# A decoder layer on eight cores: new order of work at four places, and two weight folds moved from VectorE to ScalarE

### What does this kernel compute?

```python
h = x                                          # (2, 8192, 1024) float32
z = rms_norm(h, n_pre_mix) @ w_in              # zu, zv, xr, gr: 512 columns each
y_g = gelu(zu) * (tril(w_s) @ layer_norm(gelu(zv)) + b_s)       # gmlp, chunks of 128 rows
xc = causal_dwconv(xr, conv_w, conv_b)                          # RG-LRU, 4 taps
a = exp(-8 * sigmoid(xc @ w_a + b_a) * softplus(-lam))
hr = scan(a, sqrt(1 - a * a) * sigmoid(xc @ w_x + b_x) * xc)    # h_t = a_t h_(t-1) + b_t
y = concat(rms_norm(y_g), rms_norm(gelu(gr) * hr)) @ w_out
h = h + rms_norm(y, n_post_mix)
h = h + rms_norm(attention(rms_norm(h, n_pre_x), rms_norm(mem, n_mem)), n_post_x)   # 256 memory rows
h = h + rms_norm((silu(g @ w_gate) * (g @ w_up)) @ w_down, n_post_ffn)              # g = rms_norm(h, n_pre_ffn)
```

### What was edited?

1. Start: the staged half of `w_in` for the branch comes in two column halves instead of two row halves, and is folded in 16 instructions of 256 columns; the first projection waits for the first 8. In step -1, ScalarE's convolution start goes ahead of the second tile's norm, the cast of the third tile goes behind the first cast of `xc`, VectorE's second eviction goes ahead of the second tile's square, and `busy` is left out.
2. Step 12 (`N_PRE`): the square and the sum of tile 14 go behind the gmlp's product and the first gate projection.
3. Tail of the mixing stage: on each engine the last tile's decay, clamp and gain go ahead of work on the output projection; one eviction is cut in two halves around the gain, and the norms of units 3 to 7 change places.
4. SwiGLU: the square of a result half comes ahead of its eviction and has a semaphore of its own, the residual add is done half by half, and each half is stored as soon as it is added.
5. The folds of `w_u` and `w_v` (8 instructions of 128x512 each) move from VectorE's list, after the scans of steps 1 and 3, to ScalarE's, after the second tanh and the evictions of keys in those steps.

A few semaphore counts change with it (not shown).

```diff
@@ -355,8 +355,8 @@
...
                 e.dma_start(out=xf[0][:, 4 * q:4 * q + 4, :], in_=colblk(xsT, 0, NT)[:, 4 * q:4 * q + 4, :]).then_inc(l_xf[q], 16)
-            e.dma_start(out=wxs[:, 0:4, :], in_=rows(w_in_d[:, 1024:1536])[:, 0:4, :]).then_inc(c_wxs, 16)
-            e.dma_start(out=wxs[:, 4:8, :], in_=rows(w_in_d[:, 1024:1536])[:, 4:8, :]).then_inc(c_wx2, 16)
+            e.dma_start(out=wxs[:, :, 0:256], in_=rows(w_in_d[:, 1024:1280])).then_inc(c_wxs, 16)
+            e.dma_start(out=wxs[:, :, 256:512], in_=rows(w_in_d[:, 1280:1536])).then_inc(c_wx2, 16)
             e.dma_start(out=browf[0:1, :], in_=brow_d).then_inc(c_brow, 16)
@@ -402,14 +402,16 @@
...
             for t in range(NFT):
-                e.wait_ge(f_po, 2 * (t + 1))
-                e.dma_start(out=colblk(outT, t, NF), in_=h2t[t % 2]).then_inc(f_o[t % 2], 16)
+                for hf in range(2):
+                    e.wait_ge(f_po, 2 * t + hf + 1)
+                    e.dma_start(out=colblk(outT, t, NF)[:, 4 * hf:4 * hf + 4, :],
+                                in_=h2t[t % 2][:, 4 * hf:4 * hf + 4, :]).then_inc(f_o[t % 2], 16)
                 if t + 2 < NFT:
-                    e.wait_ge(f_o[t % 2], 16 * (t // 2 + 1))
+                    e.wait_ge(f_o[t % 2], 32 * (t // 2 + 1))
                     e.wait_ge(h2s[t % 2], 16 * (t // 2 + 2))
                     e.dma_start(out=h2t[t % 2], in_=colblk(h1d, t + 2, NF)).then_inc(f_x[t % 2], 16)
-            e.wait_ge(f_o[0], 16 * (NFT // 2))
-            e.wait_ge(f_o[1], 16 * (NFT // 2))
+            e.wait_ge(f_o[0], 32 * (NFT // 2))
+            e.wait_ge(f_o[1], 32 * (NFT // 2))
@@ -557,7 +559,7 @@
...
             def gate_in(t, h):
-                e.wait_ge(c_wf, 16)
+                e.wait_ge(c_wf, 24)
                 single(0, l_gev, 2 * (t - N_PRE) + h + 1)
@@ -672,6 +674,7 @@
...
             project(0, 0)
+            e.wait_ge(c_wf, 16)
             for t in range(-1, NS - 1):
@@ -692,7 +695,7 @@
...
                     g_uv(2 * j1 + 1)
-                if 0 <= t < NS - 2:
+                if 0 <= t < NS - 2 and t != N_PRE:
                     stat(t + 2)
@@ -702,6 +705,8 @@
...
                     gate_in(t + 1, 0)
+                if t == N_PRE:
+                    stat(t + 2)
                 if i:
@@ -710,16 +715,16 @@
...
                     project(t + 2, 0)
-                if i is None:
+                if i is None and t >= 0:
                     busy(16)
...
                     project(t + 2, 0)
-                if i is None:
+                if i is None and t >= 0:
                     busy(12)
-                else:
+                if i is not None:
                     o_out(2 * i, 0)
@@ -729,7 +734,7 @@
...
                     k_values(kv(t) - 2)
-                if i is None and kv(t) is None:
+                if i is None and kv(t) is None and t >= 0:
                     busy(12)
@@ -823,17 +828,17 @@
...
             o_ystat(2)
+            o_out(4, 0)
             o_pstat(3)
-            o_out(4, 0)
             o_out(4, 1)
             o_out(5, 0)
+            o_ystat(3)
             o_pstat(4)
             o_out(5, 1)
-            o_ystat(3)
+            o_out(6, 0)
+            o_pstat(5)
             e.wait_ge(l_ln, NS)
             a_pre(0)
-            o_pstat(5)
-            o_out(6, 0)
             o_out(6, 1)
@@ -939,12 +944,12 @@
...
                     if p == 1 and t:
-                        f_stat(fsq, f_ev, 2 * t)
+                        f_stat(fsq, f_ys, 2 * t)
                 f_down(t, 0)
...
                 f_down(t, 1)
-            f_stat(fsq, f_ev, 2 * NFT)
+            f_stat(fsq, f_ys, 2 * NFT)
@@ -1088,7 +1093,7 @@
...
-            def o_evac(n):
+            def o_evac(n, halves=(0, 1)):
                 if n >= 3:
@@ -1097,7 +1102,7 @@
...
                     e.wait_ge(l_gp, 2 * (NS - N_PRE))
-                for u in range(2):
+                for u in halves:
                     p = lpair("Y", n, u)
@@ -1117,6 +1122,12 @@
...
+            def fold(dst, stage, ready, done):
+
+                e.wait_ge(ready, 16)
+                for k in range(KC):
+                    A(dst[:, k, :], stage[:, k, :], AF.Identity, scale=V(k)).then_inc(done, 1)
+
             def cast_x(t, q):
@@ -1129,7 +1140,6 @@
...
             cast_x(1, 1)
-            rstd(1)
             for t in range(-1, NS - 1):
@@ -1147,8 +1157,7 @@
...
                 if t == -1:
-                    cast_x(2, 0)
-                    cast_x(2, 1)
+                    rstd(1)
                 if t == 1:
@@ -1165,6 +1174,9 @@
...
                 cast(t + 1, 0)
+                if t == -1:
+                    cast_x(2, 0)
+                    cast_x(2, 1)
                 if j2 is not None:
@@ -1175,14 +1187,18 @@
...
                 if t == NS - 2:
+                    decay(NS - 1)
                     o_ysq(2)
...
                     k_evac(kv(t))
+                if t == 1:
+                    e.wait_ge(l_xc, 6)
+                    fold(w_u, wus, c_wus, c_fu)
+                if t == 3:
+                    fold(w_v, wus, c_wvs, c_fv)
                 if i is not None:
                     o_prstd(2 * i)
-                if t == NS - 2:
-                    decay(NS - 1)
-                elif N_PRE <= t + 1:
+                if N_PRE <= t + 1 < NS - 1:
                     o_gelu(t + 1 - N_PRE)
@@ -1253,26 +1269,28 @@
...
             o_yrstd(2)
-            o_evac(3)
+            o_evac(3, (0,))
+            gain(NS - 1)
+            o_evac(3, (1,))
             o_gelu(3)
             o_prstd(3)
-            gain(NS - 1)
-            o_evac(4)
+            o_evac(4, (0,))
             o_ysq(3)
+            o_evac(4, (1,))
+            o_yrstd(3)
             o_prstd(4)
             o_evac(5)
-            o_yrstd(3)
+            o_prstd(5)
             a_sqx(0)
-            o_prstd(5)
+            o_evac(6)
             a_rstd(0)
-            o_evac(6)
             o_prstd(6)
...
             o_evac(7)
-            o_prstd(7)
             a_qev(0, 0)
...
             a_qev(0, 1)
+            o_prstd(7)
             a_exp(0, 0)
@@ -1333,9 +1351,10 @@
...
                     b = fpair("D", t, hf)
+                    A(fsq[:, 4 * hf:4 * hf + 4, :].rearrange("p a b -> p (a b)"), b, AF.Square).then_inc(f_ys, 1)
                     for jj in range(4):
-                        A(fyg[:, 4 * hf + jj, :], b[:, jj * NF:(jj + 1) * NF], AF.Identity, scale=V(40 + 4 * hf + jj))
-                    A(fsq[:, 4 * hf:4 * hf + 4, :].rearrange("p a b -> p (a b)"), b, AF.Square).then_inc(f_ev, 1)
+                        ins = A(fyg[:, 4 * hf + jj, :], b[:, jj * NF:(jj + 1) * NF], AF.Identity, scale=V(40 + 4 * hf + jj))
+                    ins.then_inc(f_ev, 1)
                     if hf == 0 and t + 1 < NFT:
@@ -1357,12 +1376,10 @@
...
-            def fold(dst, stage, ready, done, second=None):
+            def fold(dst, stage, ready, done):
...
                 for k in range(KC):
-                    if second is not None and k == KC // 2:
-                        e.wait_ge(second, 16)
                     TS(dst[:, k, :], stage[:, k, :], V(k), ALU.mult).then_inc(done, 1)
@@ -1531,7 +1548,8 @@
...
             square(0)
-            fold(w_xr, wxs, c_wxs, c_wf, c_wx2)
+            fold(w_xr[:, :, 0:256], wxs[:, :, 0:256], c_wxs, c_wf)
+            fold(w_xr[:, :, 256:512], wxs[:, :, 256:512], c_wx2, c_wf)
             e.wait_ge(c_dera, 2)
@@ -1546,17 +1564,19 @@
...
                 if t == -1:
+                    evac(0, 1)
                     square(1)
...
                     TT(blo[0:1, :], browf[0:1, :], biasT[0:1, :], ALU.subtract).then_inc(c_blo, 1)
-                if 0 <= t < NS - 2:
+                if 0 <= t < NS - 2 and t != N_PRE:
                     square(t + 2)
...
                     o_post(2 * i - 2)
-                evac(t + 1, 1)
+                if 0 <= t:
+                    evac(t + 1, 1)
                 if j2 is not None:
@@ -1570,6 +1590,8 @@
...
                     g_prod(j2)
+                if t == N_PRE:
+                    square(t + 2)
                 if i is not None:
@@ -1592,10 +1614,7 @@
...
                     k_apply()
-                    e.wait_ge(l_xc, 6)
-                    fold(w_u, wus, c_wus, c_fu)
                 if t == 3:
-                    fold(w_v, wus, c_wvs, c_fv)
                     g_mask()
@@ -1643,22 +1662,22 @@
...
             input_gate(NS - 1)
+            clamp(NS - 1)
             o_post(2)
             o_apply(2)
-            clamp(NS - 1)
-            o_post(3)
             weigh(NS - 1)
...
             o_prod(NS - 1)
+            o_post(3)
+            o_apply(3)
             o_post(4)
-            o_apply(3)
+            o_post(5)
             a_apply(0)
-            o_post(5)
             o_post(6)
-            o_post(7)
             a_apply(1)
...
             a_max(0, 1)
+            o_post(7)
             a_norm(0, 0)
@@ -1687,10 +1706,8 @@
...
                 for hf in range(2):
```

(8 more changed lines are left out.)

### Where does the old version spend its time?

How to read it: one execution, slowest core, us unless ns; L and a number is a source line. 1 busy time by engine, 2 the same in 40 slices (tenths; PEclk the granted TensorE clock), 3 DMA queues, 4 the chain that set the end, 5 groups by cost and what they waited for, 6 DMA issues and landing times.

```text
span 1380.4 us, 22649 instructions; the slowest of 8 cores (1368.6 to 1380.4 us)
## 1 busy us (share of the span) xinstructions
PE 1210.9 (88%) x8697; PEld 840.0 (61%) x8697; DVE 742.0 (54%) x943; ACT 743.6 (54%) x1099; POOL 71.7 (5%) x82
## 2 busy tenths in 40 slices
PE   2888889999999968967779998879999999999995
PEld 0333334444434423536668787768888888888885
DVE  1579798998999668576345656312231313313131
ACT  1566667787877647577647676513242333423322
POOL 1001000000000000001100101100000000000000
PEclk9899999999999979989889999989999999999998
DMA  8364849433651324057676989890110101011000
GB/s 225 128 92 92 152 85 141 72 43 82 129 90 20 46 47 74 11 104 119 130 128 114 156 142 149 127 170 3 62 36 27 62 1 62 3 61 62 1 32 31
DMA packets 86796, 114.31 MB, mean 83 GB/s; under 512 B 2209, under 2 KB 66081, under 8 KB 85666
## 3 DMA queue, kind: packets, MB, share of 16 engines
q0 software_dynamic: 51296, 62.66, 32.1%
q1 hardware_dynamic: 35394, 50.20, 11.6%
HBM read 133.56 MB, written 33.55 MB: 121 GB/s over the span
## 4 chain that ended last, share of the span: by engine, by line
PE 59%; ACT 15%; DVE 9%; issue 7%; DMA 7%; SPq 1%; DVEq 0%; ACTq 0%; POOLq 0%
ACT mem L952 13%; PE pmem L926 11%; PE pmem L908 10%; PE pmem L911 10%; PE pmem L549 7%; PE pmem L543 5%; DMA mem<-w_down 3%; DMA mem<-xsT 3%; DVE mem L1346 3%; PE pmem L662 3%; PE pmem L512 2%; DVE mem L1354 2%; PE pmem L572 2%; PE pmem L570 2%; PE pmem L820 2%
## 5 line engine op out<-in xcount | busy, mean ns | idle before, releaser
L952 ACT ACTIVATE mem<-pmem 128x512 f32<-128x512 f32 (+7 forms) x306 | 236.9, 791 | 296.9 <-PE pmem L911 194.2
L1354 DVE SCALAR_TENSOR_TENSOR mem<-mem 128x512 f32<-128x512 f32 (+3 forms) x408 | 289.8, 776 | 140.4 <-ACT mem L952 140.1
L952 ACT ACTIVATE mem<-mem 128x512 f32<-128x512 f32 (+7 forms) x342 | 291.3, 892 | 58.9 <-DMA mem<-xsT 20.2
L1346 DVE TENSOR_TENSOR mem<-mem 128x1024 f32<-128x1024 f32 (+5 forms) x110 | 168.6, 1564 | 147.6 <-ACT mem L952 125.6
L952 ACT ACTIVATE mem<-pmem,mem 128x256 f32<-128x256 f32 (+1 forms) x288 | 124.0, 505 | 179.0 <-PE pmem L926 117.4
L1346 DVE TENSOR_TENSOR mem<-mem,pmem 128x512 bf16<-128x512 f32 (+1 forms) x96 | 69.5, 730 | 255.1 <-ACT mem L952 245.1
L908 PE MATMUL pmem<-mem 128*128 128x256 bf16 x1408 | 182.5, 273 | 0.0
L911 PE MATMUL pmem<-mem 128*128 128x256 bf16 x1408 | 182.5, 273 | 0.0
L549 PE MATMUL pmem<-mem 128*128 128x512 bf16 x640 | 156.0, 400 | 15.6 <-DVE mem L1346 15.6
L926 PE MATMUL pmem<-mem 128*128 128x256 bf16 x1408 | 158.6, 275 | 7.8 <-DMA mem<-w_down 7.8
L952 ACT ACT_TABLE_LOAD x83 | 106.5, 1283 | 92.7 <-PE pmem L572 49.5
(11 more groups left out here) (81 smaller groups left out, 868.5 us busy)
## 6 DMA issues: line engine op xcount, KB each, us to landing
h1d<-mem POOLq DMA_DIRECT2D x16, 1024.0 KB, 10.3
mem<-h1d SPq DMA_DIRECT2D x16, 1024.0 KB, 6.1
mem<-xsT POOLq DMA_DIRECT2D x13, 1024.0 KB, 11.8
h1d<-xsT SPq DMA_DIRECT2D x8, 1024.0 KB, 8.3
outT<-mem SPq DMA_DIRECT2D x8, 1024.0 KB, 4.1
mem<-xsT SPq DMA_DIRECT2D x6, 1024.0 KB, 20.5
mem<-w_in SPq DMA_DIRECT2D x3, 2048.0 KB, 14.8
mem<-w_gate POOLq DMA_DIRECT2D x8, 704.0 KB, 16.3
```

Source lines behind the costliest of these rows:

```text
L952: return e.activation(out=out, in_=in_, func=func, **kw)
L1346: return e.tensor_tensor(out=out, in0=a, in1=b, op=op)
L1354: return e.scalar_tensor_tensor(out=out, in0=a, scalar=s, in1=b, op0=op0, op1=op1)
```

### How fast was the old version?

| | us |
|---|---|
| time, median of 3 runs (lowest to highest) | 1389.04 (1387.55 to 1448.05) |
| the profiled execution: its time / span of its slowest core (core 4) | 1381.89 / 1380.4 |
| spans of the eight cores | 1368.6 to 1380.4 |
| TensorE matmul (PE) busy | 1210.9 (88% of the span) |
| VectorE (DVE) busy | 742.0 (54%) |
| ScalarE (ACT) busy | 743.6 (54%) |
| chain that ended last, by engine | PE 59%, ACT 15%, DVE 9%, issue 7%, DMA 7% |

### What happened to the run time?

| | before | after |
|---|---|---|
| time, median (lowest to highest) | 1388.3 us (1381.77 to 1448.05) | 1369.92 us (1368.47 to 1372.43) |
| the profiled execution: span of its slowest core | 1380.4 us (core 4) | 1368.7 us (core 6) |
| spans of the eight cores | 1368.6 to 1380.4 us | 1356.7 to 1368.7 us |

A forecast was written before the change was run, and what follows sets the result against it. No engine is full in the mixing stage; waits passed between in-order lists set its end. Terms of -5, -9, -9, -1.5 and +5 us sum to -19.5, from 1389.0 to 1369.5 us; predicted 1369, range 1357 to 1381 us.

The forecast's parts named there:

- the tail of the mixing stage: End of mixing stage: last gain, moved ahead of gelu and norm, ends about 8 us earlier; scan and product follow: -9 us.
- Step 12: Mixing stage, tile 14: input gate, clamp and gain no longer queue behind VectorE's 10.52 us wait; part returns: -9 us.
- The start: Convolution start ahead of the second tile's norm: taps start some 4.7 us earlier, second gates gain about as much: -5 us.
- The folds: Moved to ScalarE, about 5.5 us ahead of the next decay: nearly hidden in step 1, delaying step 3: +5 us.
- The end: SwiGLU's end: square's sum overlaps the evictions, and a first half leaves before the second is added: -1.5 us.
- The strongest way to slower: Wait moves to tile 15, residual DMA takes the tail's lead, folds delay ScalarE in full: 1394 us; slower 0.02.

### Why was the prediction right, term by term?

The forecast was 1369 us, made of five terms that sum to -19.5 us; measured were 1369.9 us, -18.4 us between the medians and -11.7 us between the two profiled executions (1381.89 and 1370.24 us). The direction holds. That the time is right within 1 us is in good part luck: the 1389.0 us that the sum starts from was high. In 42 later executions on two chips the kernel before had medians of 1381.9 and 1381.2 us. A second measurement gave 0.993 of the time before, and the median span of a core over all its executions fell from 1372.2 to 1362.5 us, so the gain is some 10 us, half of the sum. The terms for the start and for step 12 were too large, and 3 us came from a stretch that was not forecast. Below, "load n" is the moment at which the load of tile n is issued, and intervals are medians over the eight cores of one profiled execution.

The main cause of the gain is the tail of the mixing stage. There the last tile's gain stood, on ScalarE, behind a gelu with its table loads and a norm, while scan, product and the last output units waited for it. With the gain ahead of them it ends at 637.88 us in place of 646.05, and the stretch from the first residual add of the mixing stage to the first of attention shrinks from 157.5 to 148.5 us. With the tail alone put back it takes 157.4 us, and the kernel 0.9983 of the time before (0.9961 to 1.0005), that is, nearly all of the gain in time is gone; the median span of a core over all executions is 1372.1 us again. The forecast was -9 us, because the gain would end about 8 us earlier; measured -9.0, with the gain 8.2 us earlier. The lead lasted: attention's last add to the end did not grow (480.4 before, 477.3 after), and only 1.6 us were lost within attention (157.8 and 159.4).

Step 12: the forecast took VectorE's wait of 10.5 us for the tile's transfer as nearly all won, -9 us. The mechanism holds, the size does not: load 14 to load 15 went from 48.3 to 43.7 us, -4.6, and less of it reaches the end: with the new order alone in the kernel before, the median span of a core over all executions is 1370.5 us against 1372.2, and with the old order put back alone 1363.0 against 1362.5 and 1364.6. Two things were missed. The wait of 10.52 us was that of one core; over the eight it was 5.5 to 11.9 us, and with the old order put back alone 2.6 to 7.1, which left 1.4 us of the interval to win. And the freed time meets a new wait: ScalarE stands 8.68 us before the norm of tile 14, because its sum now follows a gate projection that took 5.50 us. The changed order mostly makes the step independent of when the tile lands (43.6 to 44.3 us on every core, with the new order alone in the kernel before).

The start: forecast -5 us, from taps that start some 4.7 us earlier; the wait in the row it read, 3.63 us, is less than that. Between two cores whose second tile came at the same moment (its cast at 38.13 and 38.10 us) the taps start 4.0 us earlier, and load 3 comes at 68.28 in place of 72.67 us, so the mechanism holds. But this pair is an extreme: from the second tile's cast to load 3 it took 30.5 to 34.5 us before (median of seven cores 31.5) and 27.9 to 31.9 after (29.9). Over the cores load 3 comes only 1.3 us earlier, in the middle of a spread of 61.6 to 72.7 us that goes mostly with the arrival of the first tiles, and at load 7 nothing of it is left (194.4 us before, 195.2 after). The projection behind the gates took 5.90 us for 16 matmuls, at a granted clock of 0.51 (the level of 1.2 GHz) until about 66.5 us; before it took 3.62. Whether that comes of leaving `busy` out was not tried alone, nor was the new start put back. What takes the rest of the lead between loads 6 and 7, where single cores need 31 to 37 us in either kernel, stays open.

The folds: forecast +5 us, all from step 3, and a hidden step 1. Eight folds on ScalarE put 5.1 us in front of the next decay: VectorE's clamp waits 4.23 us for the decays, and load 7 to load 8 takes 34.3 us in place of 30.1 (34.3 or more on every core). Of these 4.2 us TensorE was idle 2.3 us and took 2.0 us longer for the same 158 matmuls, at a granted clock of 0.95 in place of 1.00 (core 6 of the changed kernel and of the one with both folds back). Behind it, load 8 to load 9 takes 33.1 us in place of 34.9, and load 9 to load 10 38.9 in place of 35.2. There TensorE's clock fell to half for a while (granted 0.91 over the stretch), in the middle of a group of gate matmuls that had waited 1.80 us for ScalarE. With both folds put back on VectorE the three intervals return (30.1, 35.0 and 35.4 us), and the median span of the profiled execution is 1359.0 us against 1365.1 and 1364.2. Over all executions it is 1356.7 us (95% interval 1355.0 to 1361.7) against 1364.6 and 1362.5, so the folds cost some 6 us, and by these spans the kernel without their move is the faster one. By the ratio of times, 0.9892 (0.9845 to 0.9939), it can't be told from the changed one.

The term was about right in sum, of other parts than forecast: at most 2 us belong to the fold of step 1, and of what step 3 costs a part comes by way of the clock. The clock does not simply come and go with the folds. With the fold of `w_v` on VectorE it fell on 28 of 32 cores between load 8 and load 9 and on 10 between load 9 and load 10; with it on ScalarE on 3 and on 29. So the fall mostly moves to the next stretch: 1.8 us are won in the one and 3.7 lost in the other. What it answers to was not isolated.

The Trainium skill (TensorE: Matmul & The Clock Gate, section "Architectural detail: the array is 16× 32×32, not 1× 128×128") says that the queues of ScalarE and VectorE are "strict FIFO". The trace agrees: the decays, which before stood directly behind the keys' eviction (at 196.68 us), now follow the eight folds. The same page (section "What's actually happening") gives TensorE two clocks, 2.4 and 1.2 GHz. The trace agrees: the same 16 matmuls take 3.62 us at a granted clock of 1.00, or 5.90 with most of them at about 0.50.

The end: forecast -1.5 us; from the last eviction to the end of the span it is 12.95 us in place of 15.4, -2.4. The last sum now overlaps the eviction (1357.03, while the eviction runs from 1356.67), and the first half's store is issued at 1363.17, while VectorE works on the second until 1365.56. This order was not put back alone; but from attention's last add to the end, the two kernels with the old order took 480.4 and 481.6 us, the six with the new one 475.0 to 477.8.

Not forecast: load 13 to load 14 fell from 64.2 to 61.2 us. It is two-valued: 64.2 or 60.9 us before, at a granted clock of 0.92 or 0.97, and 59.4 to 61.3 after. The order of step 12 is not the cause, since with it alone in the kernel before the two values are there (64.2 and 61.0 to 61.5). With the folds, the tail or step 12 put back, at most one core of eight took 64.2 us; which part is the cause stays open.

The strongest way to slower, a stall that only moves to tile 15 and a tail's lead lost to the residual's transfers, did not happen: load 15 to the first residual add takes 63.4 us, 63.3 before, and the tail's 9 us last to the end.

### What carries over to other kernels?

A reordering is worth the part of a wait that every core has: take the wait on all cores, and look for what the freed engine meets next, before the row of one core goes into a sum. Where a late engine list holds the one instruction that the next stage needs behind work that is not needed yet, moving it forward can be the largest gain, here 9 us with no work saved. Moving work to an engine that is busy only 54% of the span is no gain when the work lands in front of the instruction that the step waits for.

### What did the runs show of the hardware that was not expected?

- One load of 1 MB, issued at the same point of the program, let its reader start 13.9 to 18.4 us later on the eight cores of one execution and 16.8 to 23.2 us later on those of another.
- TensorE's granted clock fell in one of two neighbouring stretches of the program according to which engine did unrelated work before: between load 8 and load 9 on 28 of 32 cores and between load 9 and load 10 on 10 with the fold of `w_v` on VectorE, on 3 and 29 with it on ScalarE. The second stretch (178 matmul records on core 6) took 38.9 us at a granted clock of 0.91 in place of 35.2 at 1.00.
